# Five pairs of gathers per attention step of tile 2, and one token tile per pair in two of the weight products

### What is the reference?

```
# first block, PEER layer: 8 heads x 16 experts = 128 experts for each token
act = gelu(einsum("td,tkd->tk", xb, expert_u[ib])) * gates      # 128 gathered rows a token
out = einsum("tk,tkd->td", act, expert_v[ib])                   # the same 128 rows of expert_v
...
gate = sigmoid(rmsnorm(h, g_ple) @ w_pg);  h = h + (p @ w_pe) * gate;  x = rmsnorm(h, g_final)
# second block
proj = rmsnorm(x, g_mix) @ w_in                                 # q, k, v, u
sb = stick_breaking_attention(q, k, v)                          # 8 heads of 64, causal
mixed = concat(rmsnorm(sb), rmsnorm(pooled))
x = x + mixed @ w_out                                           # the joint output
x = x + memory_cross_attention(rmsnorm(x), mem, w_mem_q, ...)   # 4 heads of 256, 256 memory rows
x = x + moe_ffn(rmsnorm(x), ...)                                # top 4 of 32 experts
```

### What was edited?

Three places change. The attention of tile 2 gets five pairs for each of its four steps, where it had four (`STEP[1]`). The due pairs of what follows move later: o2 from 233 to 237, n3 from 242 to 250, mq from 244 to 253, ma from 252 to 266, which lies past the last pair, 255. And the due pair of a unit of o2 or mq was such that a unit took two pairs (both tiles of pass 0 behind one, tile 2 behind the next); it now takes three pairs, one tile a pair.

```
-             {"n1": 194, ..., "at": 212, "o2": 233, "n3": 242, "mq": 244, "ma": 252},
+             {"n1": 194, ..., "at": 212, "o2": 237, "n3": 250, "mq": 253, "ma": 266},
              {}]
         PACE = [1.75, 1.0, 0.0]
-        STEP = [5, 4, 0]
+        STEP = [5, 5, 0]
...
             if name in ("o2", "mq"):
-                return due_of(name, s) + 2 * u + (s if s else j // 2)
+                return due_of(name, s) + (18 * u + 6 * (2 if s else j)) // 6
```

More of the change, by code:

```diff
@@ L1115, in build @@
         T = [{"nm": T_NM, "kv": T_KV, "n1": 131, "pg": 133, "e": 140, "f": 142, "n2": 142, "in2": 145, "at": 160},
-             {"n1": 194, "pg": 196, "e": 200, "f": 201, "n2": 201, "in2": 204, "at": 212, "o2": 233, "n3": 242, "mq": 244, "ma": 252},
+             {"n1": 194, "pg": 196, "e": 200, "f": 201, "n2": 201, "in2": 204, "at": 212, "o2": 237, "n3": 250, "mq": 253, "ma": 266},
              {}]
         PACE = [1.75, 1.0, 0.0]
-        STEP = [5, 4, 0]
+        STEP = [5, 5, 0]
         def due_of(name, s):
```

### Where does the old version spend its time?

One profiled execution on the slowest core, in us unless ns is written; L12 is line 12 of the kernel. 1 busy time (PEld: TensorE's weight loads), 2 busy tenths in 40 slices (PEclk: granted clock), 3 DMA queues, 4 the chain that ended last, 5 costly groups with the idle time before them and its releaser, 6 DMA issues. The chain is left out here.

```text
span 3055.3 us, 34653 instructions
## 1 busy us (share of the span) xinstructions
PE 2525.5 (83%) x13355; PEld 1202.6 (39%) x13355; DVE 1388.7 (45%) x3129; ACT 734.5 (24%) x2013; POOL 727.8 (24%) x655
## 2 busy tenths in 40 slices
PE   8998885686567886667689898599999999999994
PEld 4453431242113452235345687533333333333331
DVE  3957776867888766653555323521111111111113
ACT  1133332322222325432532323110001000001001
POOL 0203344334444337433533011100000000000002
PEclk9999997797778897788799999799999999999997
DMA  4329999999999999999999486599999999999996
GB/s 175 122 106 383 403 398 394 405 409 421 421 415 401 381 420 381 410 421 404 337 386 359 189 304 189 227 363 409 413 412 405 418 414 401 412 420 404 412 412 254
DMA packets 149878, 1100.83 MB, mean 360 GB/s; under 512 B 17776, under 2 KB 25200, under 8 KB 50288
## 3 DMA queue, kind: packets, MB, share of 16 engines
q0 software_dynamic: 79232, 556.31, 45.6%
q1 hardware_dynamic: 62192, 531.28, 43.6%
q10 hardware_dynamic: 8288, 11.02, 1.0%
HBM read 1067.60 MB, written 30.93 MB: 360 GB/s over the span
## 5 line engine op out<-in xcount | busy, mean ns | idle before, releaser
L2220 PE MATMUL banks<-arena,spare 128*64 128x512 f32 x2048 | 626.3, 744 | 359.2 <-ACT spare L2132 353.5
L1915 POOL DMA_INDIRECT arena<-in_expert_uv,picked x512 | 590.2, 1153 | 928.0 <-PE banks L2220 735.9
L2045 DVE SCALAR_TENSOR_TENSOR arena<-arena 128x1024 f32<-128x1024 f32 x512 | 624.2, 1228 | 346.8 <-DMA arena<-in_expert_uv,picked 335.8
L2475 PE MATMUL banks<-arena,aT 128*64 128x512 f32 (+1 forms) x4032 | 614.5, 505 | 25.3 <-DMA arena<-in_expert_w 24.6
L2220 PEld LDWEIGHTS banks<-arena,spare 128*64 128x64 f32 x2048 | 146.2, 159 | 738.0 <-ACT spare L2132 499.0
L2475 PEld LDWEIGHTS banks<-arena,aT 128*64 128x64 f32 (+1 forms) x4032 | 213.1, 126 | 401.0 <-issue 359.6
L2799 DVE TENSOR_SCALAR aT<-banks 128x512 f32<-128x512 f32 (+1 forms) x49 | 30.2, 616 | 627.9 <-PE banks L2493 627.9
L2487 PE MATMUL banks<-arena,aT 128*64 128x512 f32 (+1 forms) x2016 | 303.8, 501 | 0.7 <-DMA arena<-in_expert_w 0.7
L2415 POOL DMA_INDIRECT picked<-moe_rows,extra x32 | 30.6, 958 | 991.2 <-PE banks L2461 929.2
L2121 ACT ACTIVATE spare<-spare 128x2 f32<-128x2 f32 x256 | 51.9, 203 | 742.1 <-DVE arena L2045 741.8
L2487 PEld LDWEIGHTS banks<-arena,aT 128*64 128x64 f32 (+1 forms) x2016 | 103.6, 125 | 167.0 <-issue 144.7
(11 more groups left out here) (317 smaller groups left out, 2448.2 us busy)
## 6 DMA issues: line engine op xcount, KB each, us to landing
arena<-in_expert_w SPq DMA_DIRECT2D x192, 2048.0 KB, 35.7
arena<-in_mid_w SPq DMA_DIRECT2D x71, 1024.0 KB, 6.8
expert_rows<-aT ACTq DMA_DIRECT2D x70, 128.0 KB, 8.8
arena<-in_w_q SPq DMA_DIRECT2D x4, 2048.0 KB, 17.9
arena<-in_expert_uv,picked POOLq DMA_INDIRECT x512, 9.2
expert_rows<-arena SPq DMA_DIRECT2D x8, 1024.0 KB, 15.6
arena<-in_w_in SPq DMA_DIRECT2D x3, 2048.0 KB, 13.7
arena<-in_w_out SPq DMA_DIRECT2D x2, 2048.0 KB, 7.9
```

The costliest lines, as they stand in the source:

```text
L1915: eng.indirect_dma_start(places[place_of[n]], None, uv_rows, bass.IndirectOffsetOnAxis(ap=eidx[:, n:n + 1], axis=0))\
L2045: nc.vector.scalar_tensor_tensor(out=u, in0=u, scalar=1.0, in1=twice[tt % 2][:, n % 2, :], op0=ALU.mult, op1=ALU.mult, accum_out=dots[:, k ...
L2220: mm = nc.tensor.matmul(bank[g * HALF:(g + 1) * HALF, sum_bank[tt] + half, :], diag[:, (n + g) % NDIAG, :], places[place_of[n + g]][:, D + ...
L2475: mm = nc.tensor.matmul(bank[tile, b_, 0:width], xT[:, c % 2 * 4 + k, r0:r0 + nrows], w[:, k * D + lo:k * D + lo + width], start=c % 2 == ...
```

### How long did it take before?

| | |
|---|---|
| median of 3 runs | 3046.41 us |
| the profiled execution | 3057.18 us |
| its span | 3055.3 us |
| granted clock of TensorE over the span | 0.91 |
| PE, DVE, ACT, POOL busy | 83%, 45%, 24%, 24% |
| mean rate of DMA | 360 GB/s |

### What was predicted before the run?

Bytes were taken to set the pace from slice 3 on, except behind the gathers, where PE's order does. Terms: -42.4 + 47.4 - 0.2 = +4.8 us, 3051 against the median of 3046.41, called no change; range 3040 to 3063.

### Faster or slower?

Run time stayed within half a per cent, up by 0.31%.

The changed kernel takes 3058.28 us, the median of 11 runs (3053.66 to 3067.97), beside 3049.86 us for the kernel before (11 runs, 3040.8 to 3053.53). The ratio is **1.0031, with a 95% interval of 1.0021 to 1.0042**: 6 to 13 us slower, 9.5 by the ratio. Forecast were 4.8 us slower, called no change on its slow side. The time lies in the range, the direction is right, and the size is half of what was measured.

What follows compares the result with a forecast made beforehand.

Steps and rivals of the forecast that it cites:

- part 1: Tile 2's attention with five pairs a step: pairs 212 to 232 take 105 us, pairs 232 to 237 take 25.
- part 2: Joint output, one tile a pair: DMA bounds it at 17.6 us a unit; twelve pairs with three loads take 68 us.
- part 3: Norm and beginning of the query product: pairs 249 to 253 take 22.6 us, then 11 us and 1.9 for pair 255.
- the likeness: Attention of tiles 0 and 1, already five pairs a step: 111.0 us for pairs 160 to 180, 25 for 180 to 185.
- part 4: Behind the gathers: query product units and scores add 47.4 us on PE at clock 1.00; the wait behind changes by -0.2.
- the rival of dearer moved work: Behind the gathers, a late unit or PE clock below 1.00 costs 2 to 8 us, net +7 to +13; chance 0.12.
- The stretch of before: Kernel before, pair 212 to the end of pair 255: from 1445.5 to 1721.4 us, taken from one profiled execution.
- the gain at the end of the gathers: End of pair 255 on PE: 1679.0 us where it was 1721.4, so the gathers end 42.4 us earlier.
- The rival that steps keep their loss: Tile 2's attention steps still exceed their gathers by 5 us: 121 us for pairs 212 to 232, net +20.6; chance 0.33.
- a floor of 25.15: DMA time for five pairs of gathers in one attention step, at 5.03 us a pair.
- The sentence on what could be won back: Attention, joint output and query product lose 19.6, 3.7 and 12.4 us of DMA time against 419 GB/s, about 36 together.

Runs made afterwards that it cites:

- the early start: Kernel before with tile 2's in-projection in six pairs in place of eight: ratio 0.9978; together with three pairs a step: 0.9967.

### Why was the prediction right in its direction, and where its size came from?

The mechanism was right: the gathers ended earlier by less than the work moved behind them. Point by point, the forecast against the two profiled executions of the changed kernel. The points are the starts of the pairs that the forecast named:

| | forecast, us | changed, first | changed, second |
|---|---|---|---|
| pairs 212 to 232 (part 1) | 105 | 106.6 | 108.1 |
| pairs 232 to 237, norms' sums (part 1) | 25 | 22.1 | 23.4 |
| pairs 237 to 249, joint output (part 2) | 68 | 69.0 | 69.3 |
| pairs 249 to 253, norm (part 3) | 22.6 | 23.4 | 24.0 |
| pair 253 to the end of pair 255 (part 3) | 12.9 | 13.0 | 14.6 |
| sum | 233.5 | 234.0 | 239.3 |

- *The attention (part 1)* met its 130 us (128.6 and 131.5) by two errors that cancel: the five-pair steps took more than forecast, in the mean by 2.3 us, and the norms' sums as much less. A slip in the working is of the same kind: pair 180 starts at 1244.5 us and not at 1245.6, since its matmuls took longer than the 1.94 us taken off, so the likeness had 109.8 and 26.1 us for 111.0 and 25.
- *The joint output (part 2)* was forecast to be bound by its bytes. The changed kernel moves 421 GB/s there, so this is right, and 1.1 us short.
- *Norm and the beginning of mq (part 3)* is short by 1.1 and 0.9 us in the mean. In the second execution pair 253 took 3.52 us for 1.94, at a granted clock of 0.53 from 1664.0 to 1667.5 us:

```profile
1664.05 3.52 PE L2220 MATMUL banks<-arena,spare 128*64 128x512 f32 x8 [3.07 <-ACT spare L2132]
1667.51 3.72 PE L1222 MATMUL banks<-aT,arena 128*128 128x256 f32 x16
```

- *What stands behind the gathers (part 4)*: 47.4 - 0.2 us more were forecast, 45.1 came in both pairs of profiles. Three units one behind the other take 7.07 + 3.73 less their overlap, 10.5 each, not 10.9. No load was waited for, and the clock was 1.00 from 1680 us on. So the rival of dearer moved work is out, but for the 1.6 us of pair 253 above, which is the lowered clock at its start that this rival spoke of.
- *The stretch of before* is the term that was mis-sized most plainly. The working took 276.0 us from pair 212 to the end of pair 255, from one execution; the second has 271.3. Up to pair 233 it is 120.4 us in that first execution and 116.0, 115.5 and 114.6 in the three others with the same order there, all with the higher granted clock (0.84 or 0.85 beside 0.80).

So the gain at the end of the gathers, forecast as 42.4 us, was 42.0 in the first pair of profiles and 32.0 in the second, 37 in the mean. Of these 5.4 us, 2.3 are the stretch of before and 3.1 the pairs 237 to 255 of the changed kernel; with 2.1 less behind the gathers the 4.8 us become 8.1 at the turned shares. Two profiles of each kernel are few for such sizes, and the timed runs say 9.5, with 6.4 to 12.8 in their interval. The working met the first pair almost to the digit, and this was luck: the execution I worked from was a long one, at 10.8 us above the median of its kernel. I had stated this and used it only to shift the level. It should have widened the sum, since the excess lay in part in the very stretch that the gain was computed from.

The rival that steps keep their loss was in part right: five-pair steps took 26.7 us in the mean of twelve (four profiles) against a floor of 25.15, so some 1.6 us per step stayed of the 5 that the working saw. Its full form, 30 us a step, didn't come.

The sentence on what could be won back also holds: DMA time lost against the floor was there, and most of it was regained (337 to 385 GB/s, 397 to 421). It bought the gathers' end and not the kernel's. The experiments show the reason from both sides: 52 us of products moved behind the gathers gave back 24, and three pairs a step, with DMA no fuller than before, gave 0.29%.

The rows also show why a pair more in a step costs so unequally. Between the sums of a step and the next logits stand one, two or three pairs. In the first step, at a granted clock of 0.82, 0.85 and 0.86, three pairs a step take 18.6 us, four (second execution of before) 22.8 and five (first execution) 25.0. The fourth pair of the step brings a wait of 2.88 us of PE for ACT and 1.94 us of matmuls. The fifth brings its 1.94 us and a wait of 0.29 us. So the first pair that was added cost 4.2 us and the next 2.2. This is read from the rows of three kernels; no run took apart why ACT is late with the one and ready with the other.

### What carries over to other kernels?

When two streams share the engines and one has to end before a serial tail, ask what stands behind the last transfer and not how full the queue is. Pacing side work so that DMA never starves pays only if the side work still ends with the transfers; here the better order starves DMA in the attention and ends the side work among the last gathers. It stops paying where the gathers end last. Even there their bytes alone were not the bound: with three pairs and the early start DMA moved 350 to 370 GB/s from 1550 to 1700 us, beside the 419 of gathers with no side work.

And take the rows from more than one execution where the effect is below one per cent: two profiles of one kernel differed by 12.7 us in their spans, more than the change was worth. Put the granted clock of a stretch beside its time before comparing it with the same stretch of another execution.

### What did the runs show that I had not expected?

The scatter between executions of one order is not spread evenly, and in tile 2's attention it is a matter of TensorE's clock. Pair 212, ahead of which the order is the same, starts at 1437.9 us in one profile of before and at 1445.5 in another; PE was busy 1090.9 us up to there in the one and 1103.1 in the other, at a granted clock of 0.88 and 0.87. The stretch from pair 212 to pair 233 varied by up to 6 us over equal orders (114.6 to 120.4), with PE busy 72.0 and 79.2 us. The waits between the engines, which one would suspect first, don't explain it: in the first step they are 6.98 and 2.88 us in both executions of before, and from pair 212 to 233 PE was idle 41.2 us in the longer one and 42.6 in the shorter. The piece behind the gathers, where PE works at a granted clock of 1.00, repeats to 0.1 us (49.2 and 49.2). In the attention, where PE has gaps, the clock differed between executions, and one profile's price carried an error of 4 to 6 us in 120.
